# MLP up product: the samples move past stationary weights, their matmuls placed one by one between those of a pair's first two products

## The diff under test

The sample rows now move and the weights are stationary: for each of the 8 slices of 128 input features and each tile, one matmul of 128 columns (the weights' high part with the samples' high and low parts) and one of 64 columns (the weights' low part with the samples' high part). The result is already turned, in two parts, so the fold is gone. VectorE adds the two parts after ScalarE's copy and does relu and square, which were ScalarE's. In the 14 pairs with seven products, the 32 small matmuls stand between those of the first two products; in the two plain pairs they stand in one block.

```diff
@@ ScalarE
             def sample_copy(w):
 
                 act.wait_ge(up_s, w + 1)
+                if w:
+                    act.wait_ge(fs_f, 2 * w - 1)
                 act.activation(scp[:, :, :], ps[:, 4, 0:2 * P].rearrange("p (a n) -> p a n", a=2), ACT.Copy).then_inc(s_cp, 1)
 
             def hidden_sample(w):
 
-                act.wait_ge(up_f, w + 1)
-                if w:
-                    act.wait_ge(fs_l, w)
-                x = ps[:, 5, 0:2 * SROWS].rearrange("p (a n) -> p a n", a=2)
-                act.activation(fsf[:, :, :], x, ACT.Relu).then_inc(fs_f, 1)
-                act.wait_ge(fs_f, 2 * w + 1)
-                act.activation(fsf[:, :, :], fsf[:, :, :], ACT.Square).then_inc(fs_f, 1)
                 act.wait_ge(fs_f, 2 * w + 2)
                 act.activation(fs[:, :, w, 0, :], fsf[:, :, :], ACT.Copy).then_inc(fs_h, 1)
@@ VectorE (called once for each pair, in a pair behind the first addition and the first tile's low part)
+            def hidden_sample_sum(w):
+
+                dve.wait_ge(s_cp, w + 1)
+                dve.tensor_tensor(fsf[:, :, :], scp[:, :, 0:SROWS], scp[:, :, SROWS:], ALU.add).then_inc(fs_f, 1)
+                dve.wait_ge(fs_f, 2 * w + 1)
+                dve.scalar_tensor_tensor(out=fsf[:, :, :], in0=fsf[:, :, :], scalar=0.0, in1=fsf[:, :, :], op0=ALU.max, op1=ALU.mult)\
+                    .then_inc(fs_f, 1)
@@ TensorE
+            def sample_high(w, t, k):
+
+                pe.matmul(ps[:, 4, t * P:(t + 1) * P], up_operand(w, t, 0)[:, k * P:(k + 1) * P], xs[:, k, :, :].rearrange("p a n -> p (a n)"),
+                          start=k == 0, stop=False, skip_group_check=True)
+
+            def sample_low(w, t, k):
+
+                return pe.matmul(ps[:, 4, t * P:t * P + SROWS], up_operand(w, t, 1)[:, k * P:(k + 1) * P], xs[:, k, 0, :],
+                                 start=False, stop=k == KD - 1, skip_group_check=True)
+
             def up_sample(w):
 
                 if w:
                     pe.wait_ge(s_cp, w)
-                both = up_tile(w)
-                out = ps[:, 4, 0:2 * P].rearrange("p (a n) -> p a n", a=2)
-                for k in range(KD):
-                    for part in range(2):
-                        mm = pe.matmul(out, xs[:, k, :, :].rearrange("p a n -> p (a n)"), both[:, :, part, k * P:(k + 1) * P],
-                                       start=k == 0 and part == 0, stop=k == KD - 1 and part == 1)
+                for t in range(2):
+                    for k in range(KD):
+                        sample_high(w, t, k)
+                        mm = sample_low(w, t, k)
                 mm.then_inc(up_s, 1)
 
-            def up_fold(w):
-
-                pe.wait_ge(s_cp, w + 1)
-                if w:
-                    pe.wait_ge(fs_f, 2 * w - 1)
-                for t in range(2):
-                    mm = pe.matmul(ps[:, 5, t * SROWS:(t + 1) * SROWS], scp[:, 1 - t, :], fold[:, :].bitcast(f32), start=True, stop=True)
-                mm.then_inc(up_f, 1)
+            def product_beside(bank, rows_, cols_, w, t):
+
+                (ah, al), (bh, bl) = rows_, cols_
+                for k in range(4):
+                    c = slice(k * P, (k + 1) * P)
+                    pe.matmul(ps[:, bank, :], bh[:, c], ah[:, k, :], start=k == 0, stop=False, skip_group_check=True)
+                    sample_high(w, t, k)
+                    pe.matmul(ps[:, bank, :], bh[:, c], al[:, k, :], start=False, stop=False, skip_group_check=True)
+                    sample_low(w, t, k)
+                    mm = pe.matmul(ps[:, bank, :], bl[:, c], ah[:, k, :], start=False, stop=k == 3, skip_group_check=True)
+                    if k == 3:
+                        mm.then_inc(up_m, 1)
+                    sample_high(w, t, 4 + k)
+                    mm = sample_low(w, t, 4 + k)
+                if t:
+                    mm.then_inc(up_s, 1)
@@ TensorE, up_pair
-                product(1, block_of(1, 0), columns(wu, 1, 1), True)
+                pe.wait_ge(s_cp, w)
+                product_beside(1, block_of(1, 0), columns(wu, 1, 1), w, 0)
                 pe.wait_ge(c_relu, 8 * N_PLAIN + 2 * q if q else 2)
-                product(0, block_of(0, 0), columns(wu, 1, 0), True)
                 pe.wait_ge(w_lo, U_M + 2 * w + 2)
-                up_sample(w)
+                product_beside(0, block_of(0, 0), columns(wu, 1, 0), w, 1)
                 pe.wait_ge(t_lo, 2 * q + 1)
                 pe.wait_ge(c_cp, 3 * q + 1)
                 if q == 0:
                     pe.wait_ge(s_lo_r, 2)
                 product(0, sum_of(S2), columns(tw, 1, 0), False)
-                up_fold(w)
```

More of the change, by code:

```diff
@@ L300, in build @@
         folds = sem("fold_set")
-        up_c, up_s, up_f, up_m = (sem("up_" + n) for n in ("plain", "sample", "sample_folded", "product"))
+        up_c, up_s, up_m = (sem("up_" + n) for n in ("plain", "sample", "product"))
         c_cp, s_cp, c_add, c_relu, f_r = (sem(n) for n in ("part_copied", "sample_copied", "part_added", "hidden_relu", "hidden_ready"))
@@ L1534, in _ @@
             sum_low(S1, 1)
+            hidden_sample_sum(0)
             up_low(2, 0)
@@ L1543, in _ @@
                 .then_inc(s_lo_r, 1)
+            hidden_sample_sum(1)
             up_sums_last(2)
@@ L1565, in _ @@
                     up_low(w + 1, 0)
+                hidden_sample_sum(w)
                 if w + 1 < N_PAIR:
@@ L2129, in _ @@
             plain_up(1, 0, 0, 1)
-            up_fold(0)
             plain_up(1, 1, 1, 1)
@@ L2133, in _ @@
             plain_up(1, 2, 0, 0)
-            up_fold(1)
             plain_up(1, 3, 1, 0)
@@ L2146, in down_tile_free @@
                 elif p == 1:
-                    if j == 0:
-                        pe.wait_ge(fs_f, 2 * N_PAIR)
                     if j == 1:
```

## The computation

```python
h = x + rms_norm(m @ w_out, g_post_mix)
f = jnp.square(jax.nn.relu(rms_norm(h, g_pre_mlp) @ w_mlp_up)) @ w_mlp_down
return h + rms_norm(f, g_post_mlp)
```

## Baseline

| what | us |
|---|---|
| time, median of 3 runs | 1290.06 (1289.16 to 1290.25) |
| the profiled execution's own time | 1288.5 |
| its span | 1286.8 |
| TensorE (PE) busy | 1271.6 (99%) |
| VectorE (DVE) busy | 731.0 (57%) |
| ScalarE (ACT) busy | 506.6 (39%) |
| the chain that ended last: PE | 93% of the span |
| PE busy from 643 to 928 us (most of the 14 pairs) | 284.69 of 285.00 |

### Profiler output for the unedited kernel

One profiled execution on the slowest core, in us unless ns is written; L12 is line 12 of the kernel. 1 busy time (PEld: TensorE's weight loads), 2 busy tenths in 40 slices (PEclk: granted clock), 3 DMA queues, 4 the chain that ended last, 5 costly groups with the idle time before them and its releaser, 6 DMA issues.

```text
span 1286.8 us, 17190 instructions
## 1 busy us (share of the span) xinstructions
PE 1271.6 (99%) x6843; PEld 1116.1 (87%) x6843; DVE 731.0 (57%) x1238; ACT 506.6 (39%) x950; POOL 102.8 (8%) x148
## 2 busy tenths in 40 slices
PE   8999999999999999999999999999999999999997
PEld 7999989999999998888888888888888888888885
DVE  6488842222222225646976565666553466886976
ACT  7355634111111133534543333333334334344653
POOL 4002672000000000100000000000000000000110
PEclk9999999999999999999999999999999999999999
DMA  9211011111111116422142424242477732244552
GB/s 277 88 34 34 18 34 39 42 42 49 50 33 50 50 33 199 145 91 74 58 180 105 166 104 166 104 167 102 171 269 254 252 107 82 82 117 150 163 176 107
DMA packets 42096, 143.50 MB, mean 112 GB/s; under 512 B 5250, under 2 KB 5330, under 8 KB 39946
## 3 DMA queue, kind: packets, MB, share of 16 engines
q1 hardware_dynamic: 37632, 127.48, 29.3%
q0 software_dynamic: 4240, 14.66, 3.8%
q10 hardware_dynamic: 146, 0.27, 0.1%
HBM read 103.74 MB, written 39.75 MB: 112 GB/s over the span
## 4 chain that ended last, share of the span: by engine, by line
PE 93%; DVE 3%; ACT 2%; issue 1%; DMA 0%; DVEq 0%; ACTq 0%
PE ps L1707 11%; PE ps L1708 11%; PE ps L1709 11%; PE ps L2188 8%; PE ps L2187 8%; PE ps L2189 8%; PE ps L2062 7%; PE ps L2064 7%; PE ps L2063 7%; PE ps L1957 7%; PE ps L2044 2%; PE ps L1728 2%; PE ps L2196 1%; PE ps L2195 1%; DVE pr L1267 1%
## 5 line engine op out<-in xcount | busy, mean ns | idle before, releaser
L1707 PE MATMUL ps<-xn,wr 128*128 128x384 f32 (+2 forms) x624 | 209.2, 335 | 0.0
L1708 PE MATMUL ps<-xn,wr 128*128 128x384 f32 (+2 forms) x624 | 206.8, 331 | 0.0
L1709 PE MATMUL ps<-xn,wr 128*128 128x384 f32 (+2 forms) x624 | 206.6, 331 | 0.0
L2188 PE MATMUL ps<-op 128*128 128x512 f32 x448 | 175.8, 393 | 0.0
L2187 PE MATMUL ps<-op 128*128 128x512 f32 x448 | 175.3, 391 | 0.0
L2189 PE MATMUL ps<-op 128*128 128x512 f32 x448 | 175.2, 391 | 0.0
L1556 DVE TENSOR_TENSOR op<-opf,op 128x512 fp32r<-128x512 f32 x112 | 81.0, 724 | 103.6 <-ACT op L1047 103.5
L1040 ACT ACTIVATE op<-opf 128x512 fp32r<-128x512 f32 x112 | 70.7, 631 | 166.4 <-DMA opf<-hidden_operands 166.4
L1145 DVE TENSOR_TENSOR wr<-raw,wr 128x1024 fp32r<-128x1024 f32 x36 | 44.5, 1235 | 139.4 <-ACT wr L710 139.4
L1707 PEld LDWEIGHTS ps<-xn,wr 128*128 128x128 f32 x624 | 117.9, 189 | 1.8
L1708 PEld LDWEIGHTS ps<-xn,wr 128*128 128x128 f32 x624 | 118.0, 189 | 1.3
(11 more groups left out here) (341 smaller groups left out, 2508.8 us busy)
## 6 DMA issues: line engine op xcount, KB each, us to landing
raw<-in_weights SPq DMA_DIRECT2D x74, 512.0 KB, 3.7
hidden_operands<-fo SPq DMA_DIRECT2D x16, 1792.0 KB, 5.9
opf<-hidden_operands SPq DMA_DIRECT2D x112, 256.0 KB, 2.7
wb<-in_weights SPq DMA_DIRECT2D x32, 512.0 KB, 4.7
xrow<-in_x_prompt SPq DMA_DIRECT2D x8, 512.0 KB, 8.3
xr<-in_x_prompt POOLq DMA_DIRECT2D x8, 512.0 KB, 5.8
residual_rows<-h POOLq DMA_DIRECT2D x8, 512.0 KB, 3.0
hb<-residual_rows SPq DMA_DIRECT2D x8, 512.0 KB, 3.7
```

What stands on the lines that cost most here:

```text
L1707: pe.matmul(out, wh, rh, start=(i == 0), stop=False)
L1708: pe.matmul(out, wh, rl, start=False, stop=False)
L1709: mm = pe.matmul(out, wl, rh, start=False, stop=(i == last))
L2188: pe.matmul(out, x[:, 0, rows_], x[:, 3, :], start=False, stop=False)
```

## Timing with the edit

Change in run time: +2.4%.

| | before | after |
|---|---|---|
| time, median, us | 1289.61 | 1320.46 |
| ratio (95% interval) | | 1.0241 (1.0228 to 1.0254) |
| span of the profiled execution, us | 1286.8 | 1319.5 |
| PE busy, us | 1271.6 | 1294.4 |
| distance between two pairs with seven products, us | 21.48 | 23.51 |

The change costs 30.85 us. The last line is read from the starts of each pair's third product: 646.05 and 925.29 us for the first and last of the 14 pairs before, 650.88 and 956.55 us after, divided by 13.

A forecast was written before the change was run, and what follows sets the result against it. TensorE's time per pair was taken to bound the up stage: 14 pairs x (0.74 + 0.64) = 19.3 us plus 1.5 us for two plain pairs, together +21 us; shaded slightly down, 1309 us, range 1297 to 1317.

The forecast's parts named there:

- a wait of 0.64 us: Before each pair's third product, which adds into bank 0: TensorE waits some 0.64 us for ScalarE's copy, in 14 pairs.
- 0.097 us for each small matmul: Up stage: each small matmul estimated at 0.097 us, a weight-load floor; 32 take 3.10 us per pair, 0.74 more than removed.
- 0.74 us more each: Two plain pairs: small matmuls cost 0.74 us more per pair than the work removed, together 1.5 us.
- The shading: Likeliest time pulled a little down from the sum of +21 us, to 1309 us, because the floor may be lower.
- the floor may be lower than estimated: Small matmuls' least time, set by the weight load, might be under the estimated 0.097 us each.
- The 2.36 us removed per pair: TensorE, up stage: sample block 1.91 us, four folds 0.36 us, about 0.09 in the matmul after them.
- TensorE as the engine that sets the end: Up stage: matmuls follow without gaps, a 512-column one every 0.23 us, so TensorE's time per pair and its waits matter.
- No cost of VectorE's new work: Up stage: moving relu and square to VectorE costs nothing, since VectorE has gaps there.
- The way to the other side: Small matmuls cost only their columns: pairs save 0.93 us, lose about 0.7 to the wait; about 1285 us; chance faster 0.05.

## Review

### Why the prediction was wrong

The forecast was 1309 us, range 1297 to 1317, slower with a chance of 0.90. The direction was right and the time, 1320.46 us, lies beyond the range. Both causes were forecast; both were priced too low.

**The main cause, which the forecast had but undersized.** The 32 short matmuls that replaced 16 of 256 columns and four folds have a weight load each, and behind a matmul of 64 or 128 columns the next load isn't covered. It shows as 0.11 us for each small matmul, whether 64 or 128 columns move. In the pairs with seven products the 32 cost 3.67 us where the old matmuls cost 2.44, and the two plain pairs took 1.21 us more each: 14 x 1.23 + 2 x 1.21 = 19.6 us of the 30.85. Three runs show it. With the small matmuls in one block instead of among the large ones they still cost 3.60 us per pair. With twice the columns in half of them a pair took 0.09 us more, not the 1.18 that a price by columns gives. With half the stationary columns, a block of 32 fell from 3.49 to 1.89 us, though a pair in which they stand among large matmuls lost only 0.36, since there most of the uncovered loads belong to the large ones.

The Trainium skill, page "TensorE: Matmul & The Clock Gate", section "LDWEIGHTS (loading the stationary operand)", gives a load's time as the stationary columns divided by 1.2, in ns. Worked out by it, an estimate is 107 ns for 128 columns and 53 ns for 64. The distances between two loads in the trace agree: 0.11 and 0.06 us.

**The second cause, a wait.** The forecast named a wait of 0.64 us in front of a pair's third product, since ScalarE's copy of bank 0 (0.60 us) had been covered by the old sample block. The wait is there in every pair; by the starts of the matmuls it costs 0.80 us, 14 x 0.80 = 11.2 us. With the old sample block merely moved ahead of the second product, and nothing else changed, a pair took 1.05 us more, 0.94 of it for that wait. The trace after shows 0.64 us of idle time, but that it equals the forecast's figure is luck: idle time leaves out what the record of the matmul before it overlaps, and the forecast's own times (copy until 730.92, small matmuls until 730.31) give 0.61. What the forecast left out: ScalarE's copy starts 0.51 us behind the start of the last large matmul (743.68 to 744.19), not 0.43, and TensorE goes on 0.15 us behind the copy's end (744.79 to 744.94), not at it.

**The step that failed: 0.097 us for each small matmul.** The forecast took it from the four folds, as the merged row's 0.55 less one duration of 0.26, over three, and got 3.10 us per pair. Measured were 3.67: 14 x 0.57 = 8.0 us too little. In the two plain pairs it forecast 0.74 us more each, and 1.21 were measured, 0.9 us too little in all. The wait adds 14 x 0.16 = 2.2 us, and the old matmuls, which cost 2.44 and not 2.36, take 1.1 off. Together that is 10.0 us, the gap between the forecast's sum (+20.8) and the result (+30.85).

The same rows held the right price. A small matmul pushes part of its cost into the matmul behind it; the forecast saw this, and counted 0.09 us in the matmul behind the folds as part of what was removed, but left it out of the price. With it, four folds cost 0.36 + 0.09 = 0.45 us, 0.112 each. At that, the sum would have been 32 x 0.112 - 2.36 + 0.64 = 1.86 us per pair, and 14 x 1.86 + 2 x 1.22 = 28.5 us, about 1318 us; with the wait at 0.80 as well, 30.8 us.

**The shading failed too.** The likeliest time was set about 2 us under the forecast's own sum, because "the floor may be lower than estimated". No row said so, and the 128-column score matmuls of the attention, which go two at a time, the next two 0.11 us later, pointed the other way.

**What held.** The 2.36 us removed per pair, but for 0.08, and TensorE as the engine that sets the end. No cost of VectorE's new work shows in the up stage, where TensorE waits for nothing but ScalarE's copy. In the stage behind it TensorE waits 1.2 us for VectorE, where the kernel before waits for none; whether the new work is the reason was not tried. The way to the other side, small matmuls at the price of their columns alone (about 1285 us), is refuted: their columns alone would take 1.43 us per pair by the forecast's rate, 3.67 were measured, and moving twice the columns in half of them added 0.09.

### What to carry to other kernels

Where weights change with every matmul, count loads as well as columns: a swap of operands that moves fewer columns gains nothing below the length of a load (0.11 us here for 128 stationary columns) and pays for every load it adds. Standing among long matmuls didn't help here, since it is the next matmul's load that a short one leaves uncovered. Price a short matmul from the start of the first to the start of the long one's successor behind the last, for part of the price sits in the distance to that successor. Price a wait by starts too: here its idle time showed 0.64 of 0.80 us. Before a block is spread out or moved, look at what it covered: here a copy by another engine of 0.6 us.

### What the runs showed of the hardware that was not expected

In the run with the small matmuls in one block, TensorE's clock fell to its lower level (1.2 GHz, granted clock 0.50; large matmuls 0.43 us apart instead of 0.23) right behind four of the 14 blocks, for eight large matmuls each, and each time cost 1.6 us, although TensorE had not waited for any engine in the stage. Such a block alone does not decide it: behind the other ten, and behind the blocks of the plain pairs, the granted clock stayed at 1.00. In the kernel with the same 32 small matmuls among the large ones, it stayed at 1.00 through the stage. So spreading them did spare about 6.4 us, but its wait and its slightly dearer small matmuls cost 14 x 0.87 = 12.2 us (23.51 against 22.64 between pairs). Which of the two, the spreading or the wait, keeps the clock up was not tried.
